# Memory-head score tiles placed beside MoBA pairs 2 and 3, memory norm, keys and values beside pair 1

### Which function is being tuned?

```python
h = rms_norm(x, g_mix); z = h @ w_in
# A: dilated windows, 6 heads   B: MoBA, 6 heads   M: 4 memory heads   + 3 gate blocks
o_a = dilated_mixer(rope(q_a) * scale, rope(k_a), v_a)
o_b = moba_attn(rope(q_b) * scale, rope(k_b), v_b)         # block 256, top 3 past blocks + own
# memory heads
kv = (rms_norm(mem, g_mem) @ w_mkv).reshape(B, 256, 2, 4, 64)
s = einsum('bshd,bmhd->bhsm', q_m * scale, kv[:, :, 0])    # no mask
o_m = einsum('bhsm,bmhd->bshd', softmax(s), kv[:, :, 1])
y = gate_a * (o_a @ w_pa) + gate_b * (o_b @ w_pb) + gate_m * (o_m @ w_pm)
x = x + y @ w_o
x = x + relu(rms_norm(x) @ w_up)**2 @ w_down
```

### Which lines change?

The memory heads' tiles leave the dilated phases 3 and 4 and are put into the MoBA phases 1 and 2: behind the last tile of each of the eight MoBA groups come two memory tiles. So that their operands exist by then, the memory norm goes to the start of the filler of phase 0, and the memory keys and values to its end, behind the query projection of the memory heads; the last two value groups of that filler now come ahead of both. The two weight tiles for this are taken from the ring where they are used. The reload of the first quarter of x waits for the last score of phase 2 instead of phase 4.

```diff
     def unit_fill(l, u, wi, qover, vover):
         pend = None
-        if u == 2:
+        if u == 1:
 
             for _ in norm_gen("mem", l, 0, 256, l * 3 + 1, (l, "mem"), lambda c: ("memload", l), to="P"):
                 yield 0.5
@@
         if u < 3:
             yield from select_steps(l, u)
-        if u == 2:
-            yield from mem_kv(l, wmem[l])
+        for t0 in (8, 12):
+            yield from v_group(l, u, wi, t0, toks, 3, vover)
         if u == 1:
+            wqm = w_next(l, T_QM)
             for tt in range(NT):
                 for ch in range(2):
-                    yield from qm_group(l, wqm[l], tt, ch)
-        for t0 in (8, 12):
-            yield from v_group(l, u, wi, t0, toks, 3, vover)
+                    yield from qm_group(l, wqm, tt, ch)
+            yield from mem_kv(l, w_next(l, T_MEM))
 
     def unit_cost(u):
-        return 64 + 8 + 32 + (21 if u < 3 else 0) + (22 if u == 2 else 0) + (64 if u == 1 else 0)
+        return 64 + 8 + 32 + (21 if u < 3 else 0) + (22 + 64 if u == 1 else 0)
@@
             if u < 3:
                 fill = None
-                if u == 1:
-                    wmem[l] = w_next(l, T_MEM)
                 wi = w_next(l, T_UNIT + u + 1)
-                if u == 0:
-                    wqm[l] = w_next(l, T_QM)
                 fill = Fill(unit_fill(l, u + 1, wi, qover[u + 1], vover[u + 1]), unit_cost(u + 1))
                 tiles = sum((tiles_B(l, u, hd, (qt,)) for qt in range(NT) for hd in range(2)), [])
+                if u > 0:
+
+                    gm = tiles_M(l, u - 1)
+                    mixed = []
+                    for t in tiles:
+                        mixed.append(t)
+                        if t["olast"]:
+                            mixed += gm.pop(0)
+                    tiles = mixed
                 put = select_put(l, u)
                 next(put)
                 if u == 0:
 
                     fill.gen = chain(select_steps(l, 0), fill.gen)
                 attend(tiles, fill, put, (16, 18, 20, 22))
+                if u == 2:
+                    m_over = last["score"]
@@
                 ga = tiles_A(l, u)
-                gm = tiles_M(l, u - 3) if u < 5 else []
+                gm = []
@@
             if u in (1, 2):
 
                 add("augz", l=l, u=u, over=(last["score"],))
-            if u == 4:
-                m_over = last["score"]
```

### Where does the old version spend its time?

How to read it: one execution, slowest core, us unless ns; L and a number is a source line. 1 busy time by engine, 2 the same in 40 slices (tenths; PEclk the granted TensorE clock), 3 DMA queues, 4 the chain that set the end, 5 groups by cost and what they waited for, 6 DMA issues and landing times.

```text
span 2240.9 us, 37991 instructions; the slowest of 8 cores (2227.9 to 2240.9 us)
## 1 busy us (share of the span) xinstructions
PE 2068.2 (92%) x12530; PEld 1041.7 (46%) x12748; DVE 1002.5 (45%) x1632; ACT 866.1 (39%) x1574; POOL 666.4 (30%) x586
## 2 busy tenths in 40 slices
PE   4698999898989999999977999989999999999997
PEld 1355666343434444444434566654444444444443
DVE  3555346433425333333575444643343444444336
ACT  4377865422413111111245788652142221111114
POOL 2222232341422333333323122314234233333331
PEclk9799999999999999999988999999999999999998
DMA  8101012643452222222331100144434312222213
GB/s 214 29 2 30 17 34 56 166 73 57 80 100 38 38 38 38 38 38 38 107 98 29 30 17 17 19 155 102 81 63 72 73 27 42 41 40 42 41 20 151
DMA packets 20044, 133.94 MB, mean 60 GB/s; under 512 B 2424, under 2 KB 2552, under 8 KB 12608
## 3 DMA queue, kind: packets, MB, share of 16 engines
q0 software_dynamic: 12672, 85.99, 21.7%
q1 hardware_dynamic: 7184, 45.50, 5.9%
HBM read 200.68 MB, written 16.78 MB: 97 GB/s over the span
## 4 chain that ended last, share of the span: by engine, by line
PE 78%; DVE 6%; issue 5%; POOL 3%; DMA 3%; ACT 2%; SPq 0%; DVEq 0%; ACTq 0%; another core or an unknown queue 0%; POOLq 0%
PE ps L1049 20%; PE ps L1058 18%; PE ps L1020 14%; PE ps L887 4%; PE ps L1040 4%; PE ps L1031 3%; PE ps L957 3%; PE ps L914 3%; POOL set L1288 2%; DMA wr<-wstream 2%; PE ps L998 2%; DVE hT L1148 1%; PE ps L947 1%; DVE tmpB L1166 1%; PE ps L898 1%
## 5 line engine op out<-in xcount | busy, mean ns | idle before, releaser
L1252 DVE TENSOR_TENSOR xT_sb<-ps,xT_sb 128x512 f32<-128x512 f32 x576 | 397.3, 691 | 579.2 <-PE ps L1058 417.5
L1058 PE MATMUL ps<-set,wr 128*128 128x512 bf16 x2008 | 455.2, 379 | 3.4 <-DVE xT_sb L1252 1.3
L1049 PE MATMUL ps<-hT,wr 128*128 128x512 bf16 x2006 | 451.2, 379 | 4.4 <-DVE hT L1148 1.3
L1306 POOL TENSOR_TENSOR set<-set 128x512 bf16<-128x512 bf16 x256 | 271.2, 1060 | 600.1 <-ACT set L1135 600.1
L1135 ACT ACTIVATE set<-ps 128x512 bf16<-128x512 f32 x256 | 152.8, 597 | 680.5 <-PE ps L1049 674.5
L1116 ACT ACTIVATE xT_sb<-ps 128x512 bf16<-128x512 f32 (+1 forms) x624 | 325.1, 547 | 155.0 <-PE ps L949 46.7
L1020 PE MATMUL ps<-hT,wr 128*128 128x512 bf16 x1498 | 363.8, 381 | 11.5 <-DVE tmpC L1247 9.2
L1049 PEld LDWEIGHTS ps<-hT,wr 128*128 128x128 bf16 x2048 | 200.3, 98 | 244.3 <-issue 3.6
L1058 PEld LDWEIGHTS ps<-set,wr 128*128 128x128 bf16 x2048 | 199.9, 98 | 244.3 <-issue 5.9
L887 PE MATMUL ps<-hT,wr 128*128 128x512 bf16 x726 | 221.2, 401 | 56.1 <-DVE hT L1148 41.7
L1020 PEld LDWEIGHTS ps<-hT,wr 128*128 128x128 bf16 x1536 | 150.8, 98 | 192.9 <-issue 14.7
(11 more groups left out here) (107 smaller groups left out, 1986.7 us busy)
## 6 DMA issues: line engine op xcount, KB each, us to landing
wr<-wstream POOLq DMA_DIRECT2D x42, 1024.0 KB, 8.1
wr<-wstream POOLq DMA_DIRECT2D x32, 960.0 KB, 7.7
wr<-wstream POOLq DMA_DIRECT2D x12, 768.0 KB, 7.5
xT_sb<-xT SPq DMA_DIRECT2D x16, 512.0 KB, 18.5
xT_sb<-xT SPq DMA_DIRECT2D x4, 2048.0 KB, 10.4
xspill<-xT_sb SPq DMA_DIRECT2D x4, 2048.0 KB, 8.2
xT_sb<-xspill SPq DMA_DIRECT2D x4, 2048.0 KB, 9.2
outT<-xT_sb SPq DMA_DIRECT2D x16, 512.0 KB, 3.8
```

The source lines that it names most:

```text
L1049: m = e.matmul(banks[s["bank"]][:, :], lhsT=wU[:, kc, s["j"] * 128:(s["j"] + 1) * 128], rhs=hT[:, kc, s["tt"] * 512:(s["tt"] + 1) * 512], ...
L1058: m = e.matmul(banks[s["bank"]][:, :], lhsT=wD[:, jj, s["co"] * 128:(s["co"] + 1) * 128], rhs=uT[s["ui"]][:, jj, :], start=jj == 0, stop=j ...
L1252: e.tensor_tensor(out=dst, in0=banks[s["bank"]][:, :], in1=dst, op=ALU.add).then_inc(sem["x"], C.up("x", i))
L1306: e.tensor_tensor(out=uT[s["ui"]][:, s["j"], :], in0=r, in1=r, op=ALU.mult).then_inc(sem["u"], C.up("u", i))
```

### How fast was the old version?

| | |
|---|---|
| time, median of 3 runs | 2241.98 us (2240.86 to 2242.38) |
| profiled execution, its own time | 2242.41 us |
| its span, slowest core (2) | 2240.9 us; all cores 2227.9 to 2240.9 |
| TensorE (PE) busy | 2068.2 us, 92% |
| VectorE (DVE) / ScalarE (ACT) / GpSimd (POOL) busy | 1002.5 / 866.1 / 666.4 us |
| chain that ended last | PE 78%, DVE 6%, issue 5%, POOL 3%, DMA 3%, ACT 2% |
| L1116 ACT exp, x624 | 547 ns mean |
| L1288 POOL, rotary addition, x48 | 1771 ns mean |

### What happened to the run time?

Run time went up by 1.3%.

The changed kernel takes 2271.51 us (2270.39 to 2272.69, 4 runs) where the kernel before takes 2242.18 in the same session: a ratio of 1.0131, 95% interval 1.0113 to 1.0148, so 29.3 us slower. The forecast was 2249 with an upper bound of 2264.

A forecast was written before the change was run, and what follows sets the result against it. TensorE was taken to bound the attention phases, so its idle places count. Per layer +15.5 in MoBA phases and -5.5 in dilated ones, twice, less 8 for the weight wait, gave +12, shaded to +7: 2249 us, range 2232 to 2264.

The forecast's parts named there:

- The dilated phases give back less than TensorE's work: Phases 3 and 4: each sheds 6.3 us, but the rotary loop leaves only -2.7 each, -5.5 per layer.
- What a memory tile costs TensorE: Each memory tile costs TensorE about 0.35 us; with the transposes, 6.3 us for 16 tiles.
- What the tiles cost in the MoBA phases: Phase 1 grows by about 8 us from the tiles, phase 2, with little room on either engine, by about 7.5.
- ScalarE's share: Phase 2: ScalarE is busy 87% too; a memory tile costs it about 0.5 us, 10 us for 16 tiles.
- The weight tile's wait: Pair 3's tile, requested earlier: 4.11 us wait and perhaps half its low clock go, 7 us in layer 0, sum about -8.
- The norm, keys and values: Memory norm, keys and values move: phase 1 sheds 5 us, which phase 0 gains.
- The shading: Whole kernel: the sum of +12 us taken down to +7, since clock and earlier reload of x may give more.

### Why the prediction had the direction right and the size wrong

A layer's attention runs in phases, one per pair of heads; 0 to 2 are MoBA, 3 and 4 dilated. The change moved the tiles of the memory heads from phases 3 and 4 to phases 1 and 2. It made the kernel 29 us slower (2271.5 for 2242.2), because there these tiles cost more than the dilated phases gave back. With the tiles left where they were, and only the memory norm, keys and values moved, the kernel took 2242.0 us, 1.3 us above the kernel before run beside it; so the loss comes with the tiles. Per layer, against that kernel, phase 1 grew by 14 us and phase 2 by 10, while phases 3 and 4 together shrank by 8: 15 to 17 us in each of the two layers.

Step by step:

- **The dilated phases give back less than TensorE's work: right on the cause, the saving put too low.** I forecast that the rotary loop (two products on VectorE, an addition of 1.78 us on GpSimd, temporaries that only two groups share) would cap the saving at 5.5 us per layer out of 12.6. It was 8.1. The loop as the cause is shown by shortening that addition to 128 of 512 columns: phases 3 and 4 fell by a further 5.7 us per layer, the loop's period from 3.38 to 2.7 us and TensorE's 4.5 us of waits there to nothing, while in the kernel before they fell by about 1 us per layer. The changed kernel gained about 10 us by this (2262.3 us, 19.0 above the kernel before beside it instead of 29.3), the kernel before nothing clear of noise (2241.4 for 2243.4).
- **What a memory tile costs TensorE: right.** 16 tiles were put at 6.3 us; with the loop out of the way, phase 3 differs by 6.1 us with and without them (39.5 and 33.4) and phase 4 by 6.7 (42.9 and 36.2).
- **What the tiles cost in the MoBA phases: the failed step.** I took 8 us in phase 1 and 7.5 in phase 2, from the load of the two busy engines, and never asked which bank the tiles need and when. Measured 14 and 10, that is 8.5 us per layer too little, 17 in all. Two output banks take turns, and with the memory pair right behind a group, the next group wants its bank two tiles after the last one closed, while VectorE, which must empty it, sits in the rotary step: value products waited 5.1 us in phase 1, up to 2.2 us at a time; in the kernel before, value products waited 0.5 us for VectorE there. With the same tiles in the middle of each group and a bank order to suit, the two phases grew by 16 us in the first layer and 18 in the second, near the 15.5 forecast, and the kernel took 2259.0 us: 11 of the 29 us are this placement. The bank waits that went are 4.1 of the 7.4 us by which the two phases of the first layer fell; that the bank is behind all of it is argued and not shown.
- **ScalarE's share: a wrong reason for a near size.** I priced a tile beside MoBA with ScalarE's 0.5 us, and so called the two phases full. With three quarters of the memory exps left out (mid-group), phase 2 fell by 0.5 us though ScalarE was relieved of 4.1, and the kernel by 3.5 in all. That the price came near 8 us was luck: TensorE's own time counts there, not ScalarE's 10 us. The 87% that I gave for ScalarE in phase 2 is of 240 to 304 us, which reaches into phase 3; in phase 2 itself it is 91% (48.79 of 53.5 us).
- **The weight tile's wait: right. The norm, keys and values: put too low where they went.** The 4.1 us wait is gone. Moved alone, this work left phase 1 shorter by 14.1 us in the first layer and 8.8 in the second; the 5.3 us between the layers fit the wait and its low clock, for which I gave 7 and 1.3. But phase 0 grew by 10.5 and 8.6 us where I had 5, so the two phases together changed by -3.6 and -0.2 us and not by -8. That is 4 us of the miss.
- **The shading.** The terms added up to 12 us slower, and I took that down to 7, since the clock and the earlier reload of x might help; no row stood behind that. The reload gained nothing: from phase 5 on the layers took 815.6 and 772.3 us (815.6 and 772.2 before). That is 5 us of the miss.

17 + 4 + 5 us too low, less 5 for the dilated phases, which gave back 2.6 us more per layer than forecast, makes 21 of the 22.5 us by which 2249 missed.

What stays open: with the tiles in mid-group, phases 1 and 2 still grow by about 8 us each (10 in phase 1 of the second layer, where the granted clock is 0.97). TensorE's busy time there grows by 7.7 and 7.4 us in the first layer, where the same tiles cost it 6.1 and 6.7 beside the dilated heads; why is not known. The short addition and the mid-group placement were not run in one kernel, so their 10 and 11 us are not shown to add. The reduction of the key groups ahead of the bank in VectorE's queue is not the difference between the kernels: put later, it made both faster, 2260.5 and 2230.7 us, and left the gap at about 30. What the norm, keys and values cost phase 0 beyond 5 us is only in part seen: in the first layer TensorE's busy time there grew by 7.0 of the 9.2 us (69.34 to 76.37), and its waits for VectorE's sine product from 3.8 to 5.7. With the norm behind the rotary groups phase 0 was no shorter (86 and 88 us for 85 and 84 in the mid-group kernel).

### What carries over to other kernels?

When work is moved between phases, price it in the new place by the buffers it takes turns in, not only by the engines it loads: count the tiles between the close of a bank and its next use, and what its reader's queue holds in that time. In the old place, look for a loop through temporaries that already closes just in time (VectorE idle for GpSimd in front of every group): what TensorE loses in work there comes back as waits. The cheap finding was beside the change: the later reduction of the key groups, which keeps VectorE from standing behind GpSimd, took the kernel before from 2240.7 to 2230.7 us.

### What did the runs show of the hardware?

- GpSimd's addition over 64 partitions takes 1.78 us for 512 columns and 0.95 us for 128: if its time is linear between the two, 0.28 us per 128 columns and about 0.67 us that do not scale, an estimate from these two. VectorE does the 64 x 512 addition of the pair's other head in 0.69 us, 2.6 times faster. The Trainium skill ("GPSIMD Engine Reference", section on elementwise work, side by side) has a ratio of 1.96 for an f32 addition of 2048 elements; here, at 512 elements per partition with a bf16 output, the measured ratio is larger.
- TensorE's busy share hid what phase 2 had room for: it was 96% in the kernel before (51.42 of 53.5 us), and 16 tiles that cost 6.1 to 6.7 us beside the dilated heads made it 8.4 us longer even in mid-group, 7.8 us of it counted as busy. That short gaps between matmuls are counted into the busy time is my reading; no run showed it.
